# Merge and PEER blocks joined into one, head 0 scored from one tile, expert rows gathered in another order

**Trace summary.** How to read it: one execution, slowest core, us unless ns; L and a number is a source line. 1 busy time by engine, 2 the same in 40 slices (tenths; PEclk the granted TensorE clock), 3 DMA queues, 4 the chain that set the end, 5 groups by cost and what they waited for, 6 DMA issues and landing times. The chain is left out here.

```text
span 2567.0 us, 13600 instructions
## 1 busy us (share of the span) xinstructions
PE 1861.2 (73%) x4611; PEld 810.4 (32%) x4611; DVE 1446.9 (56%) x2020; ACT 249.4 (10%) x519; POOL 925.2 (36%) x570
## 2 busy tenths in 40 slices
PE   6989999999899999998944346643466434664346
PEld 1234444444444444444422112221122111221122
DVE  3466662323322221214778776687768877668774
ACT  0110000000211110002111001110011100111000
POOL 0000001100000000000478676676865867666671
PEclk9999999999899999998976778766788677876678
DMA  9868997766033334762899999999999999999995
GB/s 359 315 262 331 361 361 268 254 212 216 34 131 131 131 130 165 267 224 100 326 355 423 421 422 422 422 422 421 422 421 422 422 422 422 421 422 422 421 421 232
DMA packets 187437, 818.30 MB, mean 319 GB/s; under 512 B 12283, under 2 KB 16380, under 8 KB 119083
## 3 DMA queue, kind: packets, MB, share of 16 engines
q0 software_dynamic: 80368, 566.43, 53.8%
q1 hardware_dynamic: 101904, 241.35, 25.7%
q10 hardware_dynamic: 5098, 9.68, 1.1%
HBM read 810.02 MB, written 7.40 MB: 318 GB/s over the span
## 5 line engine op out<-in xcount | busy, mean ns | idle before, releaser
L263 PE MATMUL psA<-arena 128*128 128x512 f32 x2304 | 1001.3, 595 | 7.9 <-PEq L278 3.4
L1100 DVE CUSTOM_DVE_ANT_0 arena<-arena 128x2048 f32<-128x2048 f32 x256 | 586.5, 2292 | 94.2 <-DMA arena<-in_peer_u_dram,arena 92.7
L263 PEld LDWEIGHTS psA<-arena 128*128 128x128 f32 x2304 | 436.4, 191 | 558.7 <-issue 554.5
L1475 PE MATMUL psB<-arena 128*128 128x512 f32 x704 | 325.6, 623 | 319.0 <-ACT arena L1461 315.2
L1049 POOL DMA_INDIRECT arena<-in_peer_v_dram,arena x256 | 516.6, 2018 | 85.8 <-issue 78.7
L1475 PE MATMUL psA<-arena 128*128 128x512 f32 x616 | 284.0, 622 | 308.4 <-ACT arena L1461 306.8
L1049 POOL DMA_INDIRECT arena<-in_peer_u_dram,arena x256 | 375.3, 1466 | 332.7 <-DVE arena L1094 152.4
L1113 DVE SCALAR_TENSOR_TENSOR arena<-arena 128x2048 f32<-128x2048 f32 x91 | 213.9, 2351 | 197.4 <-DMA arena<-in_peer_v_dram,arena 195.9
L1475 PEld LDWEIGHTS psB<-arena 128*128 128x128 f32 x704 | 139.1, 200 | 505.5 <-ACT arena L1461 321.8
L1475 PEld LDWEIGHTS psA<-arena 128*128 128x128 f32 x616 | 121.6, 200 | 470.2 <-ACT arena L1461 312.0
L766 DVE SCALAR_TENSOR_TENSOR arena<-arena,cols 128x1024 f32<-128x1024 f32 x120 | 154.1, 1284 | 13.1 <-DMA arena<-in_w_mod_dram 3.1
(11 more groups left out here) (213 smaller groups left out, 969.8 us busy)
## 6 DMA issues: line engine op xcount, KB each, us to landing
arena<-in_w_in_dram SPq DMA_DIRECT2D x40, 2048.0 KB, 8.1
arena<-in_w_mod_dram SPq DMA_DIRECT2D x64, 1024.0 KB, 8.0
arena<-in_w_mod_dram SPq DMA_DIRECT2D x16, 2048.0 KB, 15.5
arena<-in_w_o_dram SPq DMA_DIRECT2D x8, 2048.0 KB, 8.5
arena<-in_peer_w_q_dram SPq DMA_DIRECT2D x8, 2048.0 KB, 8.1
arena<-in_w_hy_out_dram SPq DMA_DIRECT2D x4, 2048.0 KB, 8.0
arena<-in_w_da_out_dram SPq DMA_DIRECT2D x4, 2048.0 KB, 8.1
arena<-shifted POOLq DMA_DIRECT2D x12, 512.0 KB, 4.9
```

Of the source, the lines that this page charges most:

```text
L263: last = nc.tensor.matmul(psA[0:left(k).shape[1], b % 4, :], left(k), ring[:, n % RING, k, :], start=begins and k == 0, stop=ends and k == ...
L1100: return nc.vector.tensor_tensor_reduce(row, row, h[:, t, :], 1.0, 0.0, ALU.mult, ALU.add, dots[:, par, j:j + 1])
L1475: last = nc.tensor.matmul((psA, psB)[t][:, c, :], diag[:, n % DIAGS, :], slots[:, j, c * N:(c + 1) * N], start=begins and i == 0, stop=end ...
```

**Starting point.**

| | before |
|---|---|
| median of 3 runs | 2571.18 us |
| the profiled execution, its time | 2569.54 us |
| its span | 2567.0 us |
| busy: TensorE matmul, VectorE, GpSimd, ScalarE | 73%, 56%, 36%, 10% |
| DMA, mean over the span; peer stage from 1340 us on, up to 2500 us | 319 GB/s; 418 to 422 GB/s |
| queue of the gathers: MB, share of 16 engines' span | 566.43 MB, 53.8% |
| chain that ended last: waits for u rows, v rows | DMA 12%, 8% of the span |

**Task.**

```python
x = x + g1 * rmsnorm(mix_lat, norm_post_mix[l])
h_lat = modulate(rmsnorm(x, norm_pre_ffn[l]), sh2, sc2)
# peer, for each block of 128 tokens (hx), 8 heads, 128 keys a side, top 16, dk_half 128:
q = (hx @ w_q).reshape(n, PEER_HEADS, 2, PEER_DK_HALF)
s = jnp.einsum('nhpd,phkd->nhpk', q, keys)
sv, si = lax.top_k(s, PEER_TOPK)
cand_s = (sv[:, :, 0, :, None] + sv[:, :, 1, None, :]).reshape(n, PEER_HEADS, PEER_TOPK * PEER_TOPK)
cand_i = (si[:, :, 0, :, None] * PEER_N_KEYS + si[:, :, 1, None, :]).reshape(n, PEER_HEADS, PEER_TOPK * PEER_TOPK)
top_s, top_p = lax.top_k(cand_s, PEER_TOPK)
idx = jnp.take_along_axis(cand_i, top_p, axis=-1)
g = jax.nn.softmax(top_s.astype(jnp.float32), axis=-1)
act = jax.nn.gelu(jnp.einsum('nd,nhkd->nhk', hx, u_tab[idx]), approximate=False)
wgt = (g * act.astype(jnp.float32)).astype(hx.dtype)
y = jnp.einsum('nhk,nhkd->nd', wgt, v_tab[idx])
x = x + g2 * rmsnorm(y, norm_post_ffn[l])
```

**Modification.**

- The two blocks are one. Row buffers become free in three steps: four at once, four when `peer_w_q` chunk 1 has been used (chunk 3 is loaded where chunk 2 was, for that), eight when chunk 3 has been used.
- Rows are gathered in the order u0, u1, v0, u2, v1, ..., u15, v14, v15 and go to the buffers in turn. Each gather waits for the last use of its buffer. Small per-head buffers are four deep.
- Head 0's scores are computed from tile 0 before tile 1 is multiplied; VectorE chooses head 0, then head 1 after four dot products, and from then on head + 2 after the weights of head.
- The reciprocal root has 3 Newton steps of 2 instructions (9 instructions in all), before 4 steps of 4 (18). VectorE evicts the `w_o` result with `g1` multiplied in, so `x1` takes one pass in two halves instead of two passes; ScalarE squares `x1` by halves.
- `choose` reads the scores in place, without the copy.

```diff
+def rsqrt_column(nc, ch, x, y, half, tmp):
+
+    ch.link(nc.vector.tensor_scalar(tmp.bitcast(I32), x.bitcast(I32), 1, None, ALU.logical_shift_right))
+    ch.link(nc.vector.tensor_scalar(y.bitcast(I32), tmp.bitcast(I32), -1.0, 1597463007.0, ALU.mult, ALU.add))
+    ch.link(nc.vector.tensor_scalar(half, x, -0.5, None, ALU.mult))
+    for _ in range(3):
+        ch.link(nc.vector.scalar_tensor_tensor(tmp, half, y, y, ALU.mult, ALU.mult))
+        ch.link(nc.vector.scalar_tensor_tensor(y, tmp, 1.5, y, ALU.add, ALU.mult))
...
+        last_chunk = ALL_END - 2
+        ring_at = [n % RING if n < last_chunk else (n - 2) % RING for n in range(ALL_END)]
+        ring_before = [n - RING if n < last_chunk else n - 2 for n in range(ALL_END)]
+        ring_round = [ring_at[:n].count(ring_at[n]) + 1 for n in range(ALL_END)]
...
+        U, V = 0, 1
+        order = [(U, 0)]
+        for head in range(1, ALL):
+            order += [(U, head), (V, head - 1)]
+        order.append((V, ALL - 1))
+        FREE_AT_FIRST = (88, 96, 112, 120)
+        FREE_AFTER_CHUNK_1 = (0, 8, 16, 24)
+        FREE_AFTER_CHUNK_3 = (32, 40, 48, 56, 64, 72, 80, 104)
+        homes = FREE_AT_FIRST + FREE_AFTER_CHUNK_1 + FREE_AFTER_CHUNK_3
+        slots = [at(kb, D) for kb in homes]
+        assert len(slots) == SLOTS
+        slot_of, round_of, before = {}, {}, {}
+        queue, rounds, holder = list(range(4)), [0] * SLOTS, [None] * SLOTS
+        for g in range(2 * TOPK * ALL):
+            kind, head = order[g // TOPK]
+            row = (kind, head, g % TOPK)
+            if g == 8:
+                queue = [4, 5, 6, 7] + queue
+            if g == 34:
+                queue = list(range(8, SLOTS)) + queue
+            slot = queue.pop(0)
+            queue.append(slot)
+            rounds[slot] += 1
+            slot_of[row], round_of[row], before[row] = slot, rounds[slot], holder[slot]
+            holder[slot] = row
+
+        def released(row):
+
+            kind, head, j = row
+            if kind == U:
+                return dotted, TOPK * head + j + 1
+            if j in ROWS_BY_VECTOR:
+                return added, N_VEC * head + ROWS_BY_VECTOR.index(j) + 1
+            return multiplied, N_TEN * head + ROWS_BY_TENSOR.index(j) + 1
...
+                _, _, chunk_1_used = place[OUT_END + 3]
+                _, _, chunk_3_used = place[ALL_END - 1]
+                for kind, head in order:
+                    if kind == U:
+                        pool.wait_ge(rows_chosen, head + 1)
+                    for j in range(TOPK):
+                        row = (kind, head, j)
+                        home, earlier = homes[slot_of[row]], before[row]
+                        if earlier is not None:
+                            done, value = released(earlier)
+                            pool.wait_ge(done, value)
+                        elif home in FREE_AFTER_CHUNK_1:
+                            pool.wait_ge(a_full, chunk_1_used)
+                        elif home in FREE_AFTER_CHUNK_3:
+                            pool.wait_ge(a_full, chunk_3_used)
+                            if home in (80, 104):
+                                pool.wait_ge(peer_scores_full, TT * CH)
+                        gather((u_tab, v_tab)[kind], head, j, slots[slot_of[row]]).then_inc(s_slot[slot_of[row]], 16)
...
+                square_x1(0)
+                for kq in range(4):
+                    keep_h(0, kq)
+                square_x1(1)
+                evacuate(pq_bank, q[:, 0, :])
+                keep_h(1, 0)
+                keep_q_turned(0, 0)
+                keep_h(1, 1)
+                keep_scores(0, 0)
+                keep_h(1, 2)
+                keep_h(1, 3)
+                evacuate(pq_bank + 1, q[:, 1, :])
+                keep_q_turned(0, 1)
+                keep_scores(0, 1)
+                softmax_terms(act, 0)
+                for j in range(1, CH):
                     for t in range(TT):
                         evacuate(pq_bank + TT * j + t, q[:, t, :])
...
+                    for t in range(TT):
+                        keep_q_turned(j, t)
+                    for t in range(TT):
+                        keep_scores(j, t)
+                    if j == 1:
+                        softmax_terms(act, 1)
+                        gelu(act, 0)
+
+                for head in range(ALL):
+                    if head:
+                        gelu(act, head)
+                    if head + 2 < ALL:
+                        softmax_terms(act, head + 2)
+                    act.wait_ge(weigh_order, WEIGH_LINKS * (head + 1))
+                    for i, j in enumerate(ROWS_BY_TENSOR):
+                        n = N_TEN * head + i
+                        if n >= DIAGS:
+                            act.wait_ge(multiplied, n - DIAGS + 1)
+                        nc.scalar.activation(diag[:, n % DIAGS, :], ident[:], ACT.Copy,
+                                             scale=wgt[:, head % DEEP, j:j + 1]).then_inc(diag_ready, 1)
...
+                for kq in range(4):
+                    turn_h(0, kq)
+                pe.wait_ge(h_turned_kept, 4)
+                for half in range(2):
+                    gemm_half(pe, n + half, [part(hT, 0, half)] * TT, only=0)
+                turn_h(1, 0)
+                turn_h(1, 1)
+                turn_q(0, 0)
+                score(0, 0)
+                turn_h(1, 2)
+                turn_h(1, 3)
+                pe.wait_ge(h_turned_kept, 8)
+                for half in range(2):
+                    gemm_half(pe, n + half, [part(hT, 1, half)] * TT, only=1)
+                turn_q(0, 1)
+                score(0, 1)
                 n += 2
...
                 for j in range(1, CH):
                     for half in range(2):
                         gemm_half(pe, n, [part(hT, t, half) for t in range(TT)])
                         n += 1
                         if half == 0 and j > 1:
-                            score(j - 1)
-                score(CH - 1)
+                            score_both(j - 1)
+                score_both(CH - 1)
+
+                pe.wait_ge(a_free, pq_bank + TT * CH)
+                pe.wait_ge(peer_scores_kept, TT * CH)
...
+                    cs = slice(r * N, (r + 1) * N)
+                    for t in range(TT):
+                        w = o_bank + TT * r + t
+                        v.wait_ge(a_full, w + 1)
+                        nc.vector.tensor_tensor(mix[:, t, cs], psA[:, w % 4, :], g1_row[:, cs], ALU.mult).then_inc(s_mix, 1)
...
-                    v.sem_inc(s_x1, 1)
+                    rsqrt_column(nc, ch, ss, r, half_ss, tmp)
+                    for a in range(2):
+                        cs = slice(a * C, (a + 1) * C)
+                        ch.link(nc.vector.scalar_tensor_tensor(x1[:, t, cs], mix[:, t, cs], r, x_in[:, t, cs], ALU.mult, ALU.add))
+                        v.sem_inc(s_x1, 1)
                     ch.link(nc.vector.tensor_tensor(h[:, t, :], x1[:, t, :], gain_row, ALU.mult))
-                    v.wait_ge(squares_done, TT * CH + t + 1)
-                    ch.link(nc.vector.tensor_scalar(ss, x1_sq[:, t:t + 1], 1.0 / D, EPS, ALU.mult, ALU.add))
-                    rsqrt(nc, ch, ss, r, tmp)
+                    v.wait_ge(squares_done, TT * CH + 2 * t + 2)
+                    ch.link(nc.vector.tensor_scalar(ss, x1_sq[:, t, 0:1], x1_sq[:, t, 1:2], 1.0 / D, ALU.add, ALU.mult))
+                    ch.link(nc.vector.tensor_scalar(ss, ss, EPS, None, ALU.add))
+                    rsqrt_column(nc, ch, ss, r, half_ss, tmp)
                     for kq in range(4):
                         cs = slice(kq * N, (kq + 1) * N)
                         nc.vector.scalar_tensor_tensor(h[:, t, cs], h[:, t, cs], r, shift_row[:, cs], ALU.mult, ALU.add).then_inc(s_h, 1)
-
+                ch.link(nc.vector.memset(total, 0.0))
                 v.wait_ge(s_h, 4 * TT)
                 v.wait_ge(s_iota, 16)
-                v.wait_ge(peer_scores_kept, 1)
-                choose(v, 0, 0)
-                choose(v, 1, 1)
...
-            @block.gpsimd
-            def _(pool):
-                for head in range(1, ALL):
-                    par = head % 2
-                    pool.wait_ge(rows_chosen, head + 1)
-                    for j in range(TOPK):
-                        if head > 1 and j in ROWS_BY_VECTOR:
-                            pool.wait_ge(added, all_added(head - 2) + ROWS_BY_VECTOR.index(j) + 1)
-                        elif head > 1:
-                            pool.wait_ge(multiplied, all_multiplied(head - 2) + ROWS_BY_TENSOR.index(j) + 1)
-                        gather(u_tab, par, j, slots[:, j, :]).then_inc(s_slot[j], 16)
-                    for j in range(TOPK):
-                        pool.wait_ge(dotted, TOPK * (head - 1) + j + 1)
-                        gather(v_tab, par, j, slots[:, j, :]).then_inc(s_slot[j], 16)
...
+                def choose_when_scored(head):
+                    t, j = head // PEER_HEADS, head % PEER_HEADS // 2
```

(95 more changed lines are left out.)

232 lines of the change are left out of this document (82 added, 150 removed).

**After the run.** The kernel now needs 0.5% less time.

The changed kernel takes 2557.67 us, the median of 5 runs (2556.61 to 2560.91), against 2571.18 us (2567.44 to 2573.56); the ratio is 0.995, with a 95% interval of 0.9936 to 0.9965. That is 13.5 us less, inside the predicted range, but little more than half of the 25 us forecast.

A forecast was written before the change was run, and what follows sets the result against it. The DMA engines were taken to bound the kernel from head 1 on. The last row 22 us earlier and a root 1.7 us shorter, with some gaps perhaps not appearing, made 25 us gain: 2546 us, range 2532 to 2562.

The forecast's parts named there:

- From head 1 on the DMA engines bound the kernel, and the new order can't make that faster: Heads 1 to 15: 480 gathers at 2.52 us each, DMA share 1.01 at 422 GB/s, not shortened by the new order.
- Tile 0's norm gets 9 us shorter, tile 1 no longer stands ahead of the choice (17 us), the first gather comes 26 us earlier, at 1207 us: Start: norm work about 9 us less, tile 1's product about 14 us and its wait 3 us dropped, choice 0.4 us less.
- The earlier first gather carries through: First gather to last row: first gather 26 us earlier, last row at about 2525 us, 22 us earlier.
- Chunk 1 frees four buffers at 1235 us; then 10 us for weights and 10 us of gaps: Ramp: some eight rows in by 1235 us, then 1270 us for 504 rows, 10 us weights, about 10 us gaps.
- A root shorter by 1.7 us at the end: Tail behind the last row: the same as before but for a root shorter by 1.7 us.
- The strongest way to the other side: Each head: VectorE's some 20 us before u rows idles DMA 2.6 us in 15 heads (39 us), about 2585 us; slower 0.05.

**Why the prediction was right in direction and twice too large.**

**Main cause of the measured gain.** The first rows are handed to more buffers, and earlier: four more once chunk 1 of `peer_w_q` has been used, where the kernel before kept four buffers for the first 32 rows (102 us) and let the queue run empty behind them (DMA share 0.41 between 1330 and 1340 us). With that hand-out put back in the changed kernel (choice of head 0 held for both tiles' scores, four buffers, queue empty after 32 rows, choices of heads 1 and 2 where they were) it took 2571.9 us against 2557.7 us, a ratio of 1.001 [0.9999, 1.0021] to the kernel before. With only the choice of head 0 held it took 2557.95 us, so nearly all 14 us belong to the four buffers and the empty queue, with the choices that fit them; an empty queue alone cost 3.7 us. The new hand-out with the choices where they were was not run, so the part of their places is open.

These 14.2 us are what the hand-out is worth inside the changed kernel. They come out near the net gain of 13.5 us because the other parts of the change cancel: counted from the end of the product with `w_o`, the kernel with the old hand-out has its first gather 4.3 us later than the kernel before, mostly as tile 0's norm waits for tile 1, and its first 32 rows take 1.5 us longer, but its last 480 gathers up to the final sum take 2.8 us less and what follows the sum 1.5 us less. Nor is the gain idle time alone: in the 200 us behind the `w_o` product the DMA share is 0.75 before and 0.76 after, the rate 292 and 306 GB/s.

**"From head 1 on the DMA engines bound the kernel, and the new order can't make that faster": right but for some 3 us.** The rate is 422 GB/s in both. From the last dot product of head 2 to that of head 14 (heads 0 to 15) it was 966.5 us (1459.03 to 2425.53) and is 963.6 us (1420.39 to 2383.95), 80.54 and 80.30 us a head. With the old hand-out put back, the last 480 gathers up to the final sum still took 1211.0 us, before 1213.9 us, so these 3 us don't come from the hand-out. Their cause is open.

**"Tile 0's norm gets 9 us shorter, tile 1 no longer stands ahead of the choice (17 us), the first gather comes 26 us earlier, at 1207 us": wrong in the start of the norm, and the step that lost the most.** The norm did get 9.6 us shorter, and with the choice of head 0 held for tile 1's scores the first gather came 18.9 us later, so both terms were about right. But the norm began 16 us later (3 us of them a later end of the `w_o` product in that execution), and the first gather came at 1221.76 us. VectorE's new eviction of the `w_o` result takes tile 1's last chunk at 1175.30 us ahead of tile 0's norm, whose data were complete at 1162.74 us; the forecast priced the instructions and did not follow the program order. With tile 0 normed first, the first gather came at 1207.78 us and the kernel took 2546.3 us, 11.4 us less. The missing gain is this wait. That this is just the forecast of 2546 us is in part luck: the ninth gather still came 8 us later than forecast (1242.86 us against 1235), and the way from it to the last row took 8 us less than the 1290 us reckoned.

**"The earlier first gather carries through": wrong in its mechanism.** With the choice of head 0 held, and the first gather 18.9 us later, the kernel took 2557.95 us, 0.3 us more. Only eight rows fit before chunk 1 of `peer_w_q` is used; the DMA engines then idle for 8.2 us between 1250 and 1260 us. What counts is when that chunk is used, hence TensorE's start on tile 0's h, not the moment of the first gather. From the ninth gather to the final sum it is 1286.5 us in the changed kernel, 1286.0 us with the norm first, 1286.8 us with the old roots and 1284.9 us with the late choice.

**"Chunk 1 frees four buffers at 1235 us; then 10 us for weights and 10 us of gaps": the moment was mis-sized by 22 us (1256.84 us), the weights were roughly right, the gaps too large.** Of the 22 us 11.4 are the wait for the eviction and 3 us a later end of the `w_o` product in that execution; the rest, 7 to 8 us, stays with tile 0 normed first. The gaps behind it were 2.9 us at 1335 us, where the last eight buffers wait for chunk 3, and not 10. Loading an eighth of the last weight chunk made the kernel 8.6 us faster. The 3.67 MB left out are 8.7 us at 422 GB/s, but the hole at 1335 us went with them, so the two numbers agree more closely than that run can prove.

**"A root shorter by 1.7 us at the end": right,** 1.5 us (a root took 3.45 us and takes 1.91 us). All roots together were worth 2.6 us: 3.1 us longer roots ahead of tile 0's h showed as 1.1 us, since TensorE's first product behind them then ran 2.1 us faster, the granted clock being back at 1.00 before it began.

**The strongest way to the other side,** VectorE back at the u rows too late so that the DMA engines idle in each head, did not occur: the share stays at 1.00 to 1.01 from 1340 to 2500 us. In the ramp it can: with four buffers, the queue emptied after 32 rows and the choices of 11 us among the dot products the kernel took 2583.9 us.

**What to carry to other kernels.**

Where a stream of gathers has one queue and sets the end, look for the gather that waits for something other than an earlier row, and move that event; here a start ahead of it only moved the idle time. When an eviction moves to the engine that computes the next step, check for each tile what now stands ahead of that step in program order. With few buffers, what a stall of the consumer lasts beyond the time in which the buffers' rows land is idle time of the DMA engines: with four buffers and a choice of 11 us the share fell to 0.26 to 0.29.

**What was not expected of the hardware.**

- A busy DMA share isn't always the same rate. In the kernel before, with four gathers at most in flight, the share was 0.98 at 388 GB/s from 1260 to 1300 us; with eight buffers it is 1.01 at 411 GB/s (1260 to 1300 us, changed kernel), and with the full pool 1.01 at 422 GB/s. So a share of 1 doesn't say that the rate is at its highest. The eight-buffer stretch also carries weights, so not all of the difference need be the number of gathers.
- Weights that share the engines with gathers arrive late. The loads of 2 MB of `peer_w_q` that fall between 1200 and 1360 us took 26.9 us from issue to landing in the median, before it was 10.5 us:

```profile
arena<-in_peer_w_q_dram SPq DMA_DIRECT2D x4, 2048.0 KB, 26.9
```

  The line is from the changed kernel's list of DMA issues in that stretch. By the Trainium skill, "DMA: Bandwidth & Descriptors", section "Queues, rings and completion order", each DMA engine takes turns between the queues it has work for, a packet at a time. The trace agrees in that neither stream shuts out the other: from 1200 to 1360 us, 8.39 MB of weights and 44.14 MB through the gathers' queue moved. How the turns are sized no run here shows.
- The mean DMA share falls before the last rows count as landed: in the changed kernel it is 0.20 from 2530 to 2540 us, and TensorE still waits for a row until 2539.54 us. From 2534 to 2538 us the share is 0.06 to 0.07, about one sixteenth, as if one of the 16 engines were left working. So the last row is late because the engines do not end together.
- How much a wait of TensorE costs depended on its granted clock. In the changed kernel it was 0.50, the lower of its two levels (1.2 and 2.4 GHz), from 1178 to 1194 us, which takes in most of TensorE's wait of 11.37 us and the first matmuls behind it, and 1.00 from 1196 us on. The 32 matmuls of tile 0's first chunk took 16.09 us there, and 14.00 us where the clock was back at 1.00 before they began (the run with the old roots).
